# A hybrid state-space and attention layer on eight cores: the engines' orders made anew, and the position bias through 8 copies in DRAM

**Profile.** One profiled execution on the slowest core, in us unless ns is written; L12 is line 12 of the kernel. 1 busy time (PEld: TensorE's weight loads), 2 busy tenths in 40 slices (PEclk: granted clock), 3 DMA queues, 4 the chain that ended last, 5 costly groups with the idle time before them and its releaser, 6 DMA issues.

```text
span 622.1 us, 8725 instructions; the slowest of 8 cores (616.4 to 622.1 us)
## 1 busy us (share of the span) xinstructions
PE 415.1 (67%) x3824; PEld 236.4 (38%) x3824; DVE 166.4 (27%) x275; ACT 116.9 (19%) x206; POOL 110.5 (18%) x167
## 2 busy tenths in 40 slices
PE   2999989898798298744665545565545545564645
PEld 2999978797465143411221222121212101010101
DVE  3877769899761431000000000000000000000000
ACT  4836663253313232000000000000000100000000
POOL 4889997830000100000000000000000000000000
PEclk9999999799999597975556587566767786775768
DMA  8999989989699999999999999999999999999994
GB/s 232 339 325 318 333 311 307 340 278 309 213 333 328 343 347 338 328 337 345 341 346 345 341 347 345 339 347 348 332 337 345 345 346 346 350 343 345 349 346 172
DMA packets 23386, 203.03 MB, mean 326 GB/s; under 512 B 2823, under 2 KB 4328, under 8 KB 6708
## 3 DMA queue, kind: packets, MB, share of 16 engines
q1 hardware_dynamic: 21992, 201.28, 95.2%
q10 hardware_dynamic: 1356, 1.19, 0.7%
HBM read 201.61 MB, written 0.85 MB: 325 GB/s over the span
## 4 chain that ended last, share of the span: by engine, by line
PE 41%; DMA 25%; another core or an unknown queue 17%; DVE 11%; issue 3%; ACT 1%; SPq 1%; POOLq 0%; ACTq 0%; DVEq 0%; POOL 0%
PE ps L1360 40%; DMA pair<-doubles 8%; DMA pair<-ends 7%; DMA ring<-stream 5%; DMA bt<-bias_copies 3%; DVE low L1007 3%; DVE part L1007 2%; DMA xt<-xt 2%; DVE up L1248 1%; PE ps L1363 1%; DVE bu L1007 1%; DVE agg L1133 1%; DVE bu L1292 1%; SPq L500 0%
## 5 line engine op out<-in xcount | busy, mean ns | idle before, releaser
L1360 PE MATMUL ps<-pair,h_t 128*32 128x256 f32 x1024 | 106.4, 579 | 90.1 <-DMA pair<-doubles 90.1
L1360 PE MATMUL ps<-pair,ff_t 128*32 128x512 f32 (+1 forms) x360 | 67.5, 886 | 59.7 <-DMA pair<-doubles 58.9
L1360 PEld LDWEIGHTS ps<-pair,h_t 128*32 128x32 f32 x1024 | 42.0, 153 | 149.5 <-DMA pair<-doubles 80.3
L1360 PE MATMUL ps<-h_parts,w_hi 128*128 128x256 f32 x512 | 72.4, 295 | 11.5 <-ACT w_hi L713 10.5
L1360 PEld LDWEIGHTS ps<-h_parts,w_hi 128*128 128x128 f32 x512 | 67.8, 200 | 15.1 <-ACT w_hi L713 10.5
L1007 DVE TENSOR_TENSOR ff<-ps,sg 128x128 f32<-128x128 f32 x11 | 3.2, 291 | 241.9 <-ACT sg L995 241.9
L1007 DVE TENSOR_TENSOR low<-ring,w_hi 128x1024 fp32r<-128x1024 f32 x39 | 54.5, 1403 | 11.6 <-ACT w_hi L713 10.9
L1360 PEld LDWEIGHTS ps<-pair,ff_t 128*32 128x32 f32 x360 | 13.0, 139 | 114.6 <-issue 70.0
L713 ACT ACTIVATE w_hi<-ring 128x1024 fp32r<-128x1024 f32 x40 | 41.5, 1052 | 35.1 <-PE ps L1360 33.6
L995 ACT ACTIVATE sg<-ps 128x128 f32<-128x128 f32 x11 | 3.0, 277 | 237.7 <-PE ps L1360 237.7
L1360 PE MATMUL ps<-h_parts,low 128*128 128x256 f32 x256 | 37.3, 289 | 3.0 <-DVE low L1007 3.0
(11 more groups left out here) (219 smaller groups left out, 398.5 us busy)
## 6 DMA issues: line engine op xcount, KB each, us to landing
pair<-doubles SPq DMA_DIRECT2D x53, 2048.0 KB, 51.5
ring<-stream SPq DMA_DIRECT2D x76, 1024.0 KB, 16.5
xt<-xt SPq DMA_DIRECT2D x4, 512.0 KB, 10.8
ring<-ends SPq DMA_DIRECT2D x4, 512.0 KB, 11.8
b_sb<-b SPq DMA_DIRECT2D x4, 512.0 KB, 7.1
pair<-doubles SPq DMA_DIRECT2D x1, 1024.0 KB, 46.8
pair<-ends SPq DMA_DIRECT2D x2, 512.0 KB, 47.1
bias_copies<-bias_sb ACTq DMA_DIRECT2D x1, 576.0 KB, 15.9
```

The source lines that it names most:

```text
L1360: return nc.tensor.matmul(o, a, b, start=start, stop=stop)
```

**Starting point.**

| | us |
|---|---|
| median of 2 executions (621.77 to 632.69) | 627.23 |
| the profiled execution, its own time | 623.91 |
| span of its slowest core (core 0; all cores 616.4 to 622.1) | 622.1 |
| TensorE busy on that core | 415.1 (67%) |
| VectorE, ScalarE, GpSimd busy | 166.4, 116.9, 110.5 |
| HBM read and written | 201.61 MB and 0.85 MB, 325 GB/s over the span |
| queue of the ring, its packets' share of 16 engines | 95.2% |

**Computes.**

```python
# x (1, 256, 2048), one layer; every array float32
h = rms_norm(x, attn_norm)
u, q, kc, vc, ks, vs, kw, vw, gates = split(h @ w_in)        # u 1024, q 1024, six of 256, gates 48
y_ssm = s5_glu(u, ...)      # 64 groups of 16 channels, 64 complex states a group:
                            #   dt = exp(log_dt); ab = exp(lam*dt); f = (ab - 1) / lam; bb = f * b
                            #   x_t = ab * x_(t-1) + bb @ u_t;  y = gelu(Re(c @ x_t) + d * u)
                            #   a, b = split(y @ w_glu + b_glu);  return a * sigmoid(b)
y_nsa = nsa_mixer(q, kc, vc, ks, vs, kw, vw, gates, ...)
                            # 16 heads, 4 kv heads of 64; compressed keys (blocks of 32, stride 16,
                            # an MLP w1, gelu, w2), selected blocks and a window, mixed by the gates;
                            # logits + table[rel_bucket(t - s)], the relative-position bias
x = x + concat([y_ssm, y_nsa]) @ w_out
x = x + (silu(h2 @ w_gate) * (h2 @ w_up)) @ w_down           # h2 = rms_norm(x, ffn_norm), D_FF 5632
return rms_norm(x, final_norm)
```

**Patch.** The order of every engine in the first 190 us is another one:

- `STREAM` is mixed anew: the glu tiles come ahead of `v` 1 to 3 and `key` 2 and 3, and with it the frees in `FREED`; some tiles live elsewhere (`pick`, `f_sb`, `b_sb`, `gain2`, `gain3`).
- u is spread into `up` as soon as it is there, in three parts: ScalarE takes tiles 0 to 2 and 3 to 5, VectorE evicts tiles 6 and 7 straight from PSUM with the norm's factor. Before, both engines copied all of it after the last u tile.
- VectorE forms the input weights 0 and 1, GpSimd 2 and 3 (before: VectorE 0, GpSimd 1 to 3). The whole rotation table is made on GpSimd; before, VectorE made its second half (`last_rotations`). All `low` halves are VectorE's.
- `carried` and `old_state` use one wider instruction where there were two.
- TensorE does the gate and the states earlier between the other tiles, and the readout and the glu tiles straight after `key` 1.
- The bias goes to 8 copies in DRAM, not 32, and is read by 16 DMAs of 8 partitions, not 4 of 32.

```diff
@@ -45,6 +45,7 @@
 STRIDE, BLOCK = 16, 32
 NCMP = SEQ // STRIDE - 1
 BUCKETS = 32
+COPIES = 8
 SPAN = SEQ + OWN
 EPS = 1e-6
 MASK = -1e30
@@ -62,9 +63,9 @@
 
 
 STREAM = [("u", n) for n in range(UT)]
-STREAM += [("cmp", 0), ("cmp", 1), ("q", 0), ("q", 1), ("cmp", 2), ("q", 2), ("q", 3), ("cmp", 3), ("q", 4), ("q", 5)]
-STREAM += [("q", 6), ("q", 7), ("key", 0), ("key", 1), ("v", 0), ("v", 1), ("key", 2), ("v", 2)]
-STREAM += [("glu", n) for n in range(UT)] + [("key", 3), ("v", 3), ("w1", 0), ("w1", 1)] + [("out", n) for n in range(KT)]
+STREAM += [("cmp", 0), ("q", 0), ("q", 1), ("cmp", 1), ("q", 2), ("q", 3), ("cmp", 2), ("q", 4), ("q", 5), ("cmp", 3)]
+STREAM += [("q", 6), ("q", 7), ("key", 0), ("v", 0), ("key", 1)]
+STREAM += [("glu", n) for n in range(UT)] + [("v", 1), ("key", 2), ("v", 2), ("key", 3), ("v", 3), ("w1", 0), ("w1", 1)] + [("out", n) for n in range(KT)]
 STREAM += [("ffn", n) for n in range(8 * ROUNDS)] + [("down", n) for n in range(JT * ROUNDS)]
 SLOTS = len(STREAM)
 SPLIT = [i for i, (kind, _) in enumerate(STREAM) if kind in ("u", "cmp", "key", "v")]
...
@@ -83,11 +84,10 @@
     return STREAM.index((kind, n))
 
 
-LAST_TAKE = {0: place("u", 0), 2: place("cmp", 1), 3: place("glu", 7), 19: place("out", 15), 20: place("key", 3)}
-FREED = {("u", 3): [(8, None), (9, None)], ("u", 5): [(11, "x")], ("cmp", 1): [(10, "u")],
-         ("q", 3): [(12, "rows")], ("key", 0): [(20, "blocks")], ("key", 1): [(0, "weights")], ("key", 2): [(19, "rotation")], ("v", 0): [(14, ("input", 0))],
+LAST_TAKE = {0: place("u", 0), 2: place("u", 2), 3: place("glu", 7), 19: place("out", 15), 20: place("key", 3)}
+FREED = {("u", 3): [(8, None), (9, None)], ("u", 7): [(11, "factors"), (10, "u")],
+         ("cmp", 2): [(12, "rows")], ("q", 5): [(20, "blocks")], ("q", 6): [(0, "weights")], ("key", 1): [(19, "rotation"), (13, "y")], ("v", 0): [(14, ("input", 0))],
          ("v", 1): [(15, ("input", 1))], ("v", 2): [(16, ("input", 2))],
-         ("glu", 3): [(13, "y")],
          ("v", 3): [(17, ("input", 3)), (18, ("input", 3))],
          ("out", 7): [(3, "keys")], ("out", 11): [(2, "mixed")]}
 
@@ -151,7 +151,7 @@
 
 def build(nc, stream, doubles, ends, xt_in, x_own, vecs, consts, picks, onehot, table, lam_in, dt_in, b_in, c_in, bglu_in, gatew_in, w2_in,
           ffn_gain, fin_gain, out):
-    bias_copies = nc.dram_tensor("bias_copies", [OWN, HEADS, SPAN], F32, kind="Internal").ap()
+    bias_copies = nc.dram_tensor("bias_copies", [COPIES, HEADS, SPAN], F32, kind="Internal").ap()
 
     with ExitStack() as ctx:
         base = (nc.sbuf_base + 63) // 64 * 64
...
         xt = at(96, "xt", [P, KT, SEQ])
-        b_sb = [at(kib, f"b_sb{n}", [P, QP, 2, NS]) for n, kib in enumerate((179, 96, 100, 179))]
+        b_sb = [at(kib, f"b_sb{n}", [P, QP, 2, NS]) for n, kib in enumerate((179, 96, 108, 179))]
...
         sq_sum = at(120, "sq_sum", [P, 4, SEQ])
         hot = at(124, "hot", [BUCKETS + 1, SPAN])
         bias_sb = at(125.25, "bias_sb", [HEADS, SPAN])
-        pick = at(126.5, "pick", [GROUPS, COLS])
         up = at(120, "up", [P, PAIRS, NCH + OWN])
-        f_sb = [at(kib, f"f_sb{n}", [P, QP, 2, NS]) for n, kib in enumerate((120, 131))]
+        f_sb = [at(kib, f"f_sb{n}", [P, QP, 2, NS]) for n, kib in enumerate((104, 131))]
         w_t = [at(kib, f"w_t{n}", [P, 2, QP, NS]) for n, kib in enumerate((141.5, 135))]
         w_blk = at(147, "w_blk", [P, QP, 2, 2, NS])
         bu = at(163, "bu", [P, 2, PAIRS, OWN])
...
                         sp.wait_ge(du_done, 1)
-                    elif free == "x":
-                        sp.wait_ge(h_done, 4)
-                        sp.wait_ge(xo_done, 1)
-                        sp.wait_ge(sqs_done, 4)
...
+                if i == place("q", 0):
                     sp.dma_start(gate_w[:], gatew_in[:, :, :, :]).then_inc(gw_in, 16)
-                if i == place("glu", 3):
+                if i == place("v", 1):
 
                     sp.wait_ge(first_turned_done, 1)
-                    sp.wait_ge(wt_done, 3)
+                    sp.wait_ge(wt_done, 2)
                     sp.dma_start(c_sb[:].rearrange("p r i h -> p (r i h)"), c_in[:, :]).then_inc(c_sem, 16)
                 if i == place("key", 3):
 
...
                     sp.dma_start(x1[:], x_own[:, :]).then_inc(xo_in, 16)
-                    slot_used(sp, given_up(19))
-                    for to, of in ((gain2, ffn_gain), (gain3, fin_gain)):
-                        sp.dma_start(to[:], of[:, :]).then_inc(gain_in, 16)
+                    sp.wait_ge(states_done, 1)
+                    for to, of in ((gain2[:], ffn_gain), (gain3, fin_gain)):
+                        sp.dma_start(to, of[:, :]).then_inc(gain_in, 16)
                 load(i)
 
             for k in range(PAIRS_OF_SLOTS):
...
                 step(nc.gpsimd.memset(pow_out[:, 1, :, OUT - 1:], 1.0))
                 step(nc.gpsimd.memset(pow_out[:, 0, :, OUT - 1:], 0.0))
                 product(pow_out[:, 1, :, 6:7], pow_out[:, 0, :, 6:7], pow_in[:, 1, :, 3:4], pow_in[:, 0, :, 3:4],
...
-            input_weights(1)
-            input_weights(2)
             pool.wait_ge(sum_ps, 1)
             pool.wait_ge(bias_out, 16)
-            pool.wait_ge(f_ps, 4)
             nc.gpsimd.memset(up[:, :, NCH:], 0.0).then_inc(zero_done, 1)
-
-            pool.wait_ge(cols_done, 1)
+            input_weights(2)
+            pool.wait_ge(first_wt_done, 2)
             for i in range(2):
                 step(nc.gpsimd.tensor_copy(rot[:, i, :, 0], cols[:, i, :]))
             step.wait()
-            for m in (1, 2, 4, 8):
+            for m in (1, 2, 4, 8, 16):
                 rotations(m)
             step.wait()
-            nc.gpsimd.sem_inc(half_rot_done, 1)
+            nc.gpsimd.sem_inc(rot_done, 1)
 
             input_weights(3)
             own_turned(0)
...
-                          bias_sb[:].unsqueeze(1).broadcast_to([HEADS, OWN, SPAN])).then_inc(bias_out, 16)
+                          bias_sb[:].unsqueeze(1).broadcast_to([HEADS, COPIES, SPAN])).then_inc(bias_out, 16)
 
             def weights_block(n):
 
-                if n == 0:
-                    act.wait_ge(first_wt_done, 1)
+                if n < 2:
+                    act.wait_ge(first_wt_done, n + 1)
                 else:
-                    act.wait_ge(wt_done, n)
+                    act.wait_ge(wt_done, n - 1)
                 act.wait_ge(cst_in, 16)
                 if n == 0:
...
-                if n == 2:
-                    act.wait_ge(first_wt_done, 1)
-                if n == 3:
-                    act.wait_ge(wt_done, 1)
+                if n >= 2:
+                    act.wait_ge(first_wt_done, n - 1)
                 bank = 4 + 2 * (n % 2)
                 copy(f_sb[n % 2][:].rearrange("p r i s -> p (r i s)"),
                      ps[:, bank:bank + 2, :].rearrange("p b c -> p (b c)")).then_inc(f_done, 1)
 
-            def spread(q, s, a, b):
-
-                copy(up[32 * s:32 * s + 32, 4 * a + q:4 * b:4, 0:NCH], u_t[32 * q:32 * q + 32, a:b, s:OLD:STEP])
+            def spread(s, a, b):
+
+                for q in range(4):
+                    copy(up[32 * s:32 * s + 32, 4 * a + q:4 * b:4, 0:NCH], u_t[32 * q:32 * q + 32, a:b, s:OLD:STEP])
 
             def own_inputs(m):
                 b = block_of(m)
...
+            act.wait_ge(h_done, 4)
+            act.wait_ge(xo_done, 1)
             factors(0)
             hi(11)
+            act.wait_ge(proj_done, 3)
+            act.wait_ge(sum_ps, 1)
+            act.wait_ge(bias_ps, 1)
+            act.wait_ge(bias_out, 16)
+            spread(3, 0, 3)
             hi(12)
+            spread(2, 0, 3)
             factors(1)
             hi(13)
+            spread(1, 0, 3)
             weights_block(0)
             hi(14)
+            spread(0, 0, 3)
             hi(15)
             factors(2)
+            act.wait_ge(proj_done, 6)
+            spread(3, 3, 6)
             hi(16)
+            spread(2, 3, 6)
             hi(17)
+            spread(1, 3, 6)
+            spread(0, 3, 6)
             factors(3)
-            hi(18)
-
             act.wait_ge(proj_done, UT)
-            act.wait_ge(bias_ps, 1)
-            act.wait_ge(bias_out, 16)
-            act.wait_ge(f_ps, 4)
-            for q in range(4):
-                spread(q, 3, 3, UT)
-            hi(19)
-            for q in range(4):
-                spread(q, 2, 3, UT)
             act.wait_ge(zero_done, 1)
-            for q in range(4):
-                spread(q, 3, 0, 3)
-            hi(20)
-            for q in (2, 3):
-                spread(q, 1, 0, 3)
-            for q in range(4):
-                spread(q, 2, 0, 3)
             for q in range(4):
                 last = copy(up[96:128, q::4, NCH:], u_t[32 * q:32 * q + 32, :, OLD:])
             last.then_inc(upa_done, 1)
-            hi(21)
+            hi(18)
+            own_inputs(0)
+            own_inputs(1)
+            hi(19)
+            weights_block(1)
+            hi(20)
```

(245 more changed lines are left out.)

**Effect.** The kernel now needs 2.1% more time.

The changed kernel takes 635.94 us (median of 9 executions, 634.76 to 638.39) where the kernel before takes 623.49 us beside it (median of 8). The ratio is 1.0208 with a 95% interval of 1.0188 to 1.0228: slower by 2.1%. Each ratio in this text is taken beside the kernel before on the same chip and from executions in which neither die ran in the slower state that some executions show, so it can differ a little from the quotient of the medians. The forecast was 620 us, within 611 to 630.

What follows compares the result with a forecast made beforehand. The prediction took the span to be set by what the ring's queue moves, at about 345 GB/s late. It summed 622 - 5 (order) - 1 (bytes) + 2 (bias) = 618, plus 2 us for the call: 620 us, range 611 to 630.

Steps and rivals of the forecast that it cites:

- the price of the bias: Bias reads on ScalarE's queue: 16 in place of 4, at 0.6 us each, land it some 7 us later; priced at 2 us.
- The backlog: Ring's queue where the bias lands: transfers were already queued, as the slot asked for at 246.6 us took 34 us.
- The win of the order: Low-rate slices, mainly the gap of 155 to 171 us: 5 us won of the 10 lost from 124 to 171 us.
- the way to a slower time that the prediction named: GpSimd's whole rotation table delays VectorE's turns; readout 15 us later, glu tiles fill the ring, 636 us; slower 0.05.
- gains only where the rate was low before: In the reordered stage, time is won or lost only where DMA engines go short; at most some 15 us against 340 GB/s.
- The fewer bytes: The bias copies to DRAM write 0.44 MB less, worth 1 us.

**Why the prediction was wrong.**

The forecast was 620 us: 5 us won by the new order, 1 us by fewer bytes, 2 us lost by a later bias. Measured were 635.94 us, 2.1% over the 623.49 us of before.

**The main cause is the bias read in pieces of 8 partitions.** With the bias part alone put back in the changed kernel (32 copies, 4 reads of 32 partitions), it took 626.32 us beside 626.19 of before: the whole slowdown was gone. With 16 reads kept but each made 32 partitions wide, it took 627.18 us, level with before as well. With 32 copies in DRAM and the 16 reads of 8 partitions kept, it was 1.7% slower than before (1.5 to 1.9%). So neither the number of reads nor the number of copies did it, but their width.

**The step that failed is the price of the bias.** The prediction took the later landing to be issue time alone, 7 us, and the cost to be 2 us, since the ring had a backlog. The bias landed 21.3 us later (226.2 us, not 204.9), and its cost measured some 13 us, the difference between the ratios 1.0208 and 1.0002 with and without the bias part. Of the 21.3 us, 5.5 come from a later first read, 6.5 from the issue of 16 reads, which the prediction had right, and 9.3 pass behind the last issue. The prediction left out the first of these terms and the last, and the last is the larger: it comes from how a read is spread. The DMA queue of ScalarE shows, beside its 512 rows of 1 KB, 8 packets more for each read of 8 partitions and 16 for each of 32. Read as one closing packet on each engine that takes part, the rows lie on 8 of the 16 DMA engines, 64 on each, where before 32 lay on each. The pace of the queue agrees: beside the same stream it moved 83 packets in 4 us with reads of 8 partitions and 170 with reads of 32. All engines were full with the ring's 8 KB packets (DMA share 0.98 and 0.96 in the two stretches of 10 us from 200 to 220 us). An estimate from these rows: if each small packet waits for one ring packet, that is 8 KB at 345 / 16 = 21.6 GB/s, 0.38 us, and 0.05 us for its own 1 KB. With the closing packets there are 80 on an engine in the changed kernel, 34 us; with 16 wide reads 48, 21 us; before 36, 15 us. Measured from first issue to first use are 36.3, 23.9 and 20.5 us. The order and most of the size agree; that the packets take turns one by one is inferred from these times, and from the same pace of an engine in both. The new bias part in the kernel before took 40 us for the same 80 packets, which this estimate leaves open.

The Trainium skill, "DMA: Bandwidth & Descriptors", section "Why a DMA increments its semaphore by 16 and not by 1", states that a DMA is cut over the largest number of engines, up to 16, that divides the slowest dimension of both sides: 8 for 8 partitions, 16 for 32. The packet counts agree. Its section "Queues, rings and completion order" states that each engine goes round its queues at packet granularity. The landing times fit turns of one packet of the bias for one of the ring.

**The backlog was real but short.** In the changed kernel TensorE was done with its last slot before the attention stage at 207.7 us, and what was asked for by then lasted until about 228 us. Before, TensorE took the next output tile at 217.0 us, and no hole opened; after, the bias landed at 226.2 us, and behind it lie 12 us of bias sums, softmax and first products until the next output tile at 238.3 us. From 230 to 240 us the DMA engines moved 29 GB/s. The prediction counted a backlog of 34 us read from a slot asked for at 246 us; it had to be read where TensorE stops. The new order also made it shorter. With the same bias part in the kernel before, TensorE was done with its last slot at 195.9 us and the transfers lasted until about 224 us, 28 us and not 20. There the bias part cost 1.0%, in the new order 2.1%. Against 340 GB/s the two slices from 223 us lose 12.4 us, and the spans differ by 13.8.

**The win of the order was there, and larger than forecast, but given back.** The 5 us of the forecast came to nothing in the whole: with the bias part put back the ratio is 1.0002. In that run the slices from 124 to 171 us lose 1.0 us against 340 GB/s and not 10.1: 9 us won where the prediction took 5. The S5 part ends 8 us earlier, so GpSimd's full rotation table did not hold it up, which was the way to a slower time that the prediction named. But ahead of 125 us the same run loses 14.9 us and not 4.9. There, in the changed kernel, TensorE now waits for VectorE's evictions into `up`, which stand before the gate: 1.3 us idle ahead of the last `low` product, 1.85 us ahead of the gate, then on six of eight cores 2.9 to 4.0 us inside the gate. On the slowest core the granted clock is 0.50 from 84 to 96 us, so the 32 matmuls of states 0 and 1 take 7.1 us at 1.2 GHz (32 of the same form took 3.7 us at full clock, with the gate moved), and from 92 to 96 us the DMA engines move nothing. The low clock is no mark of the gap alone: on a core without it TensorE was busy for 2.8 of the 6 us ahead of 80 us, the clock was 0.50 from there on too, and the same matmuls took 7.1 us. A second, smaller hole at 106 to 110 us (DMA share 0.44 and 0.39) was not tried. The Trainium skill, "TensorE: Matmul & The Clock Gate", Part 1, states that half rate is the default and activity releases it. Here the clock fell after these idle stretches and rose again under the matmuls that followed. The prediction looked for gains only where the rate was low before, and took stretches that were full as safe.

With the gate's matmuls moved behind the first queries and the bias part put back, the kernel took 0.9962 of before (0.9939 to 0.9986), against 1.0002 with the bias part alone put back. So the place of the gate explains perhaps 2.5 us of the 10 given back. The rest, VectorE's evictions ahead of it and the low clock, was seen in the trace but not tried by itself.

**The fewer bytes** are there (0.41 MB written, 0.85 before, an estimated 1.3 us at 340 GB/s), but no run shows their worth: with 32 copies in place of 8 and the narrow reads kept, the ratio was 1.0171, no higher than the 1.0208 of the changed kernel.

**What to carry to other kernels.**

When a DMA is cut into narrower ones, count the engines that each of them uses, not only the issues: the packets per engine set how long it waits behind a full stream. Price a delay of a stage that releases ring slots against the transfers outstanding at the moment when the engine stops, not against the backlog of another time. When an order is made anew, look for new waits in the stretches that were full as well; in this kernel, bound by what the ring's queue moves, a new hole counted nearly in full (12.4 of 13.8 us).

**What the runs showed of the hardware that I had not expected.**

- 512 KB in 16 reads of 8 partitions landed 36.3 us after the first issue, in 16 reads of 32 partitions 23.9 us, while the DMA engines moved some 335 GB/s in both.
- TensorE stood 2.9 to 4.0 us after 125 of the 128 short matmuls (12 columns) recorded for the gate, with no wait that the profile shows, on six of eight cores, and up to 6.3 us with the bias part put back. With the same matmuls behind 32 of 256 columns, 1.29 to 1.48 us passed for all 128 without a gap. The traces speak for a shortage of instructions, which no run tested: TensorE stopped at the same instruction each time, a 16 KB packet of instructions started inside the gap or just ahead of it (80.0 to 82.6 us in the changed kernel), and TensorE went on 2.4 to 3.4 us later. On the cores without the gap that packet had started at 76 us, ahead of the burst.
